# ScalarE issues the transposes of the activation halves in a decoder block's feed-forward, in place of SyncE

### Which function is being tuned?

```python
D_MODEL = 2048; SEQ = 256; D_FF = 4 * D_MODEL
...
u = rms_norm(h, mlp_norm_w[layer]) @ w_up[layer]          # 256 x 8192
h = h + jnp.square(jax.nn.relu(u)) @ w_down[layer]        # 256 x 2048
```

### Which lines change?

`r_turn` moves from SyncE's program into ScalarE's. The two transposes of a = 0 are issued at step 1 behind `r_halve(0)` and the second square; the two of a = 1 are issued behind the first `f_hi`, which is at step 3. In a first down pair (`JOIN_FIRST`) that is before the rounding of the next weights, `mlp_hi`; in a second up pair it is behind it. The waits, the tiles and the number of transposes stay.

```diff
@@ SyncE
-            def r_turn(n, a):
-                sp.wait_ge(r_halved, n + 1)
-                if n % 2:
-                    sp.wait_ge(r_turned, 32 * n)
-                    src, dst = r_half1[:, a, 0:NTOK, :], f_half1
-                else:
-                    if n:
-                        sp.wait_ge(f_joined, n - 1)
-                    src, dst = r_half0[:, a, :, :], f_half0
-                sp.dma_start_transpose(dst[:, a, :, :], src.rearrange("p t n -> p (t n)")).then_inc(r_turned, 16)
...
-                    if m and (m - 1) % 4 < 2 and j in TURN_AT:
-                        p = (m - 1) // 4 * 2 + (m - 1) % 4
-                        for a in range(2):
-                            r_turn(2 * p + TURN_AT.index(j), a)
-
-            TURN_AT = (5, 6)
@@ ScalarE
+            def r_turn(m, a):
+                p = m // 4 * 2 + m % 4
+                n = 2 * p + a
+                act.wait_ge(r_halved, n + 1)
+                if a:
+                    act.wait_ge(r_turned, 32 * n)
+                    src, dst = r_half1, f_half1
+                else:
+                    if n:
+                        act.wait_ge(f_joined, n - 1)
+                    src, dst = r_half0, f_half0
+                for pl in range(2):
+                    act.dma_start_transpose(dst[:, pl, :, :], src[:, pl, 0:NTOK, :].rearrange("p t n -> p (t n)")) \
+                        .then_inc(r_turned, 16)
...
                         if before is not None and (m % 4, j) == JOIN_FIRST:
                             f_hi(before, JOIN_AT[m % 4].index(j))
+                            r_turn(before, 1)
                         mlp_hi(*nxt)
                         roundings(*nxt)
...
                         if j == 1:
                             r_halve(before, 0)
                             square(before, 1)
+                            r_turn(before, 0)
                         if j == 2:
                             r_halve(before, 1)
                         if j in JOIN_AT[m % 4] and (m % 4, j) != JOIN_FIRST:
                             f_hi(before, JOIN_AT[m % 4].index(j))
+                            if j == JOIN_AT[m % 4][0]:
+                                r_turn(before, 1)
```

### What does the profiler show before the change?

The page is one execution under the profiler, slowest core; times in us unless marked ns, Lnnn a source line. Parts: engine busy times, 40 slices in busy tenths (PEclk is TensorE's granted clock), DMA queues, the critical chain, the costliest instruction groups (busy, mean ns, idle before and its releaser), DMA issues.

```text
span 1985.6 us, 25599 instructions
## 1 busy us (share of the span) xinstructions
PE 1971.4 (99%) x9007; PEld 1628.3 (82%) x9007; DVE 1487.8 (75%) x1769; ACT 1241.7 (63%) x1427; POOL 175.3 (9%) x179
## 2 busy tenths in 40 slices
PE   9999999999999999999999999999999999999999
PEld 8888888888887888888888888888788888878877
DVE  5777777777788766677675566577798799788878
ACT  6666666767776555555774444558657755865773
POOL 2110120112232221110000000000000000000000
PEclk9999999999999999999999999999999999999999
DMA  7777887889997666666896766767767766866865
GB/s 249 207 206 201 216 205 203 216 228 247 240 225 226 198 193 192 199 191 190 224 242 193 215 200 237 212 212 217 204 220 223 207 196 207 219 209 192 233 190 170
DMA packets 332193, 419.52 MB, mean 211 GB/s; under 512 B 147248, under 2 KB 147696, under 8 KB 331840
## 3 DMA queue, kind: packets, MB, share of 16 engines
q1 hardware_dynamic: 331184, 415.23, 73.3%
q10 hardware_dynamic: 448, 2.24, 0.3%
q0 software_dynamic: 464, 0.77, 0.2%
HBM read 382.46 MB, written 2.16 MB: 194 GB/s over the span
## 4 chain that ended last, share of the span: by engine, by line
PE 85%; DVE 6%; ACT 5%; issue 2%; DMA 2%; ACTq 0%; POOL 0%; DVEq 0%; SPq 0%; POOLq 0%
PE ps L807 20%; PE ps L809 20%; PE ps L808 20%; PE ps L1104 7%; PE ps L1105 7%; PE ps L1109 7%; DVE wlo L2413 2%; ACT f_st L1777 2%; DMA f_half<-r_half 2%; ACT whi L1712 1%; DVE t_lo__92 L2424 1%; PE ps L986 1%; PE ps L755 1%; ACT ust L1740 1%; DVE wlo L2418 1%
## 5 line engine op out<-in xcount | busy, mean ns | idle before, releaser
L1848 DVE TENSOR_TENSOR wlo<-raw,whi 128x1024 fp32r<-128x1024 f32 x450 | 569.5, 1272 | 328.3 <-ACT whi L1229 326.8
L1229 ACT ACTIVATE whi<-raw 128x1024 fp32r<-128x1024 f32 x450 | 473.2, 1057 | 323.2 <-PE ps L809 312.4
L807 PE MATMUL ps<-whi,xT_hi 128*128 128x512 f32 x1268 | 498.3, 393 | 0.0
L809 PE MATMUL ps<-whi,xT_lo 128*128 128x512 f32 x1268 | 493.8, 389 | 0.0
L808 PE MATMUL ps<-wlo,xT_hi 128*128 128x512 f32 x1268 | 493.6, 389 | 0.0
L809 PEld LDWEIGHTS ps<-whi,xT_lo 128*128 128x128 f32 x1268 | 238.0, 188 | 50.2
L807 PEld LDWEIGHTS ps<-whi,xT_hi 128*128 128x128 f32 x1268 | 238.1, 188 | 48.7 <-issue 1.4
L808 PEld LDWEIGHTS ps<-wlo,xT_hi 128*128 128x128 f32 x1268 | 238.2, 188 | 47.5
L2413 DVE TENSOR_TENSOR wlo<-raw,whi 128x1024 fp32r<-128x1024 f32 x186 | 219.5, 1219 | 41.8 <-ACT whi L1712 41.8
L1712 ACT ACTIVATE whi<-raw 128x1024 fp32r<-128x1024 f32 x187 | 192.5, 1053 | 92.8 <-PE ps L1109 92.7
L1104 PE MATMUL ps<-whi,fT_hi 128*128 128x512 f32 x416 | 163.6, 393 | 6.9 <-DVE fT_lo L2521 5.8
(11 more groups left out here) (358 smaller groups left out, 2871.8 us busy)
## 6 DMA issues: line engine op xcount, KB each, us to landing
raw<-in_w_in SPq DMA_DIRECT2D x319, 512.0 KB, 4.3
raw<-in_w_up SPq DMA_DIRECT2D x128, 512.0 KB, 4.3
raw<-in_w_down SPq DMA_DIRECT2D x128, 512.0 KB, 4.6
raw<-in_w_ssm_out SPq DMA_DIRECT2D x64, 512.0 KB, 4.3
raw<-in_w_attn_out SPq DMA_DIRECT2D x32, 512.0 KB, 4.1
raw<-in_w_out SPq DMA_DIRECT2D x32, 512.0 KB, 4.2
arow<-arows SPq DMA_DIRECT2D x16, 512.0 KB, 4.9
x_in<-in_x SPq DMA_DIRECT2D x4, 512.0 KB, 8.3
```

The costliest lines, as they stand in the source:

```text
L807: mm(dst, xh, whi[sl][:, kk, :], start=(s == 0 and kk == 0), stop=False)
L809: last = mm(dst, xl, whi[sl][:, kk, :], start=False, stop=(s == US - 1 and kk == UK - 1))
L1229: A(whi[s % SLOTS][:, :, :], raw[s % SLOTS][:, :, :], ACT.Copy).then_inc(hi_ready, 1)
L1848: V.tensor_tensor(wlo[s % SLOTS][:, :, :], raw[s % SLOTS][:, :, :], fp(whi[s % SLOTS][:, :, :]), ALU.subtract).then_inc(lo_ready, 1)
```

### What were the times without the change?

| | before |
|---|---|
| median of 3 runs | 1985.65 us (1985.53 to 1986.33) |
| the profiled execution | 1987.6 us |
| its span | 1985.6 us |
| TensorE busy with matmuls (PE) | 1971.4 us, 99% |
| VectorE busy (DVE) | 1487.8 us, 75% |
| ScalarE busy (ACT) | 1241.7 us, 63% |
| transposes of the halves, issued by SyncE | 32, median 5.1 us from issue to landing |

### Faster or slower?

The kernel now needs 1.9% more time.

The kernel now takes 2023.39 us (median of 5 runs, 2021.57 to 2025.78) against 1985.72 us: 1.0193 times as long, 95% interval 1.0182 to 1.0204. That is 37.7 us lost, where some 10 were forecast.

What follows compares the result with a forecast made beforehand. TensorE was taken to bound the feed-forward. Down-pair losses of 8 to 12 us and up-pair losses of 0 to 8 us, less small `fT_lo` gains, made some 10 us: 1996 us, between 1986.5 and 2009 us.

Steps and rivals of the forecast that it cites:

- The direction: Whole kernel: slower by over 0.2%, given a chance of 0.75; within 0.2% was given 0.17.
- the main mechanism: In ScalarE's queue: issuing transposes takes ScalarE's own time, where nothing computes meanwhile; SyncE had that time to spare.
- The hold of a couple: In ScalarE's queue: each issue of two transposes holds it about 2.5 to 3.5 us, 16 times.
- The first couple of the down pair: First down pair, behind the second square: the hold fills ScalarE's 3.06 us wait, so `f_hi` starts near 1399 as before.
- The second couple of the down pair: Between `f_hi` and step 4's weight rounding: TensorE loses 2 to 3 us each time, 8 to 12 us in four rounds.
- the gains of `fT_lo`: Step 4 of first down pairs: earlier transposes could give back at most TensorE's 5.8 us wait; small gains were subtracted.
- The up pair: Second up pair, before step 5's rounding: two couples take 5 to 7 us, costing 0 to 8 us over four.
- The way to a faster kernel: On ScalarE's queue: holds well under a microsecond, earlier landings, no `fT_lo` waits, about 1981 us; chance 0.08 (faster by over 0.2%).

### Why was the prediction wrong?

The direction and the main mechanism were right; the sum was not: some 10 us were forecast, and 37.7 were lost. Terms put at nothing came to 17 us (lateness carried on to the first step of the down pair, 8.5; half clock, 5.3; the first couple of the down pair, 3.2), and the second up pair cost some 10 us where 0 to 8 were given.

A couple is the two transposes of one half (a = 0 the first couple, a = 1 the second). Two couples are issued in the second up pair and two in the first down pair of each of four rounds, 16 in all. The main cause of the loss is that ScalarE's queue stands still while it issues the transposes, so that the weights behind are rounded late and TensorE waits for them: 66.4 us of holds, behind which ScalarE is idle for 52.8 us. With every transpose back on SyncE and ScalarE merely kept busy for 51.3 us at the same places, the kernel took 2022.47 us against 1988.57, +33.9 us of the change's 37.7.

The Trainium skill, "Perfetto Trace Analysis", section "Per-instruction lifecycle: what the profiler-reported window actually captures", says that for a DMA issued from SyncE or ScalarE the sequencer is free for its next instruction only when the descriptors have been generated. The trace agrees in that the engine is held: the next rounding began 0.1 us behind the end of the last issue. The Trainium skill's "DMA: Bandwidth & Descriptors", section "Issuing engines are not separate DMA queues", calls the sequencer's time to initiate a DMA "usually small relative to the DMA itself". Here it was not small: one issue took 2.1 us on average (66.4 us over 32), against 5.4 us from issue to landing at the median.

Step by step:

- **The hold of a couple, said to be 2.5 to 3.5 us: too small.** It measured 2.6 to 6.2 us, 4.15 on average. The estimate doubled shortest and median times of single transposes. But the two of a couple are not alike: on ScalarE the first took 1.25 to 1.33 us, the second up to 4.9. A median of all says nothing of a sum: the trace of the kernel before showed 5.58 us for one couple, and the 16 couples held SyncE for 66.3 us in all, which is what ScalarE then paid.
- **The first couple of the down pair, said to fill idle time: only in part.** ScalarE's 3.06 us of waiting for the transposes did go, but the roundings of step 3 stand between the issue and that wait, and ScalarE was idle before them for 4.2 to 5.4 us; TensorE lost 3.2 us there over the four rounds.
- **The second couple of the down pair, said to cost 8 to 12 us: nearly right.** TensorE lost 7.8 us at step 4, net of the old waits for `fT_lo`. The forecast's 8 to 12 us were net of them too, since they were counted from TensorE's start behind the old wait; so the gains of `fT_lo` that its sum takes off once more are counted twice.
- **The up pair, said to cost 0 to 8 us: too small.** TensorE lost 8.4 us at step 5 and 1.9 us at step 3. The two couples held ScalarE for 7.6 to 9.5 us there, not for 5 to 7.
- **Left out: lateness that outlives its step.** Each couple was priced at the first rounding behind it. But VectorE has little slack through the end of the up pair, and the first step of the down pair needs VectorE's sums: another 8.5 us there, with no transpose near it. In the second round VectorE had 0.77 us of idle time in the 16.7 us before that step.
- **Left out: the clock.** Around some of the waits the granted clock fell to half, and the matmuls there added 5.3 us to the lag.
- **The way to a faster kernel (short holds, earlier landings):** the wait for `fT_lo`, 5.8 us before, did go, but the holds were not short.

Two other causes were possible. Letting the second couple wait for the first join while SyncE still issues it cost 2.7 us by the medians (ratio 1.0017, 1.0007 to 1.0027), so its later place is a minor part. A cost of the new queue itself was not isolated: with the stand-in's 33.9 us some 4 us are left for it by the medians, and the intervals of the two ratios (1.0154 to 1.0188, and 1.0182 to 1.0204) overlap, so that it is not shown to cost anything.

With only the first couples on ScalarE the kernel took 2004.76 us, with only the second 2010.45 us, against 1988.57: +16.2 and +21.9 us. Their sum matches the whole, but by chance: at step 5 of the up pair the halves alone lose 0 and 1.8 us, together 8.4, and at the first step of the down pair 4.4 and 9.6 us, together 8.5.

### What carries over to other kernels?

A DMA issue is work of the engine that issues it. Before one is moved to a computing engine, add up how long the issues held their old queue, over all of them and in pairs as they are issued and not by the median of one, and set that against the slack of the new engine. Follow the lateness on, too: if the engines behind have no idle time, it is paid again at the next step that needs them, and waits of the matmul engine can cost clock on top.

### What did the runs show of the hardware that was not expected?

- In the changed kernel two transposes of the same size held ScalarE's queue for 2.6 us in one place (the second couple of the down pairs, 2.62 to 2.64 us in all four rounds) and for 3.3 to 6.2 us in the others. The spread was the same on SyncE's queue before (2.6 to 6.2 us). The difference lies in the second transpose of the couple: 1.34 to 1.36 us in that place, 2.05 to 4.93 us in the others, while the first took 1.25 to 1.33 us everywhere. What the long ones met was not isolated and stays open.
- The granted clock fell to half (2.4 to 1.2 GHz) for a stretch behind a wait of 2.42 us (1369 us) and behind or near the end of waits of 3.4 us (1414, 1774 and 1954 us). It did not behind a wait of 3.41 us in the second round (1594 us). With the second couples alone on ScalarE it fell behind two waits of 1.05 and 0.72 us close together (1566 us), and did not behind one of 2.50 us (1411 us). So the length of a single wait does not tell whether the clock falls.
